# Griffin-style hybrid block on eight cores: every engine's order written out, p*v signalled by halves, key copies issued by ScalarE

**Profiler page.** The page is one execution under the profiler, slowest core; times in us unless marked ns, Lnnn a source line. Parts: engine busy times, 40 slices in busy tenths (PEclk is TensorE's granted clock), DMA queues, the critical chain, the costliest instruction groups (busy, mean ns, idle before and its releaser), DMA issues. The chain is left out here.

```text
span 512.4 us, 6356 instructions; the slowest of 8 cores (503.5 to 512.4 us)
## 1 busy us (share of the span) xinstructions
PE 463.0 (90%) x2460; PEld 390.1 (76%) x2460; DVE 353.8 (69%) x432; ACT 304.9 (59%) x379; POOL 94.6 (18%) x89
## 2 busy tenths in 40 slices
PE   4899997799989999998999999979999999588565
PEld 2789885678768899886789998857899988466454
DVE  4667677859938954296599444873993567899782
ACT  4475456946894865175848532857486238876621
...
GB/s 204 334 10 53 186 75 278 178 97 44 183 228 49 43 41 70 62 6 248 158 48 57 28 89 43 44 293 79 44 80 4 89 41 88 311 282 298 90 0 42
DMA packets 17468, 58.87 MB, mean 115 GB/s; under 512 B 2749, under 2 KB 2749, under 8 KB 17438
## 3 DMA queue, kind: packets, MB, share of 16 engines
...
HBM read 53.87 MB, written 0.72 MB: 107 GB/s over the span
## 5 line engine op out<-in xcount | busy, mean ns | idle before, releaser
L745 DVE TENSOR_TENSOR w_lo<-w_lo_f,w_hi 128x1024 fp32r<-128x1024 f32 (+2 forms) x73 | 93.0, 1294 | 24.7 <-ACT w_hi L394 24.4
L394 ACT ACTIVATE w_hi<-w_lo_f 128x1024 fp32r<-128x1024 f32 (+2 forms) x81 | 82.3, 1046 | 21.5 <-DMA w_lo_f<-in_slabs 20.9
L1216 PE MATMUL ps_x<-w_lo,h_hi 128*128 128x256 f32 x192 | 54.3, 283 | 0.0
L1217 PE MATMUL ps_x<-w_hi,h_lo 128*128 128x256 f32 x192 | 54.3, 283 | 0.0
L1215 PE MATMUL ps_x<-w_hi,h_hi 128*128 128x256 f32 x192 | 54.3, 283 | 0.0
L1152 PE MATMUL ps_a<-h_hi,w_hi 128*128 128x512 f32 x128 | 40.7, 400 | 3.3 <-DVE w_lo L745 3.3
L930 DVE TENSOR_REDUCE mx<-ps_s 128x1 f32<-128x1024 f32 x16 | 19.5, 1220 | 34.7 <-PE ps_s L1244 34.6
L558 ACT ACTIVATE probs<-ps_s,ngm 128x1024 f32<-128x1024 f32 x16 | 17.9, 1116 | 39.9 <-DVE ngm L932 39.8
L1152 PE MATMUL ps_b<-h_hi,w_hi 128*128 128x512 f32 x128 | 40.7, 399 | 0.0
L1152 PE MATMUL ps_a<-h_lo,w_hi 128*128 128x512 f32 x128 | 39.6, 390 | 0.0
L1152 PE MATMUL ps_b<-h_lo,w_hi 128*128 128x512 f32 x128 | 39.6, 390 | 0.0
...
## 6 DMA issues: line engine op xcount, KB each, us to landing
w_lo_f<-in_slabs SPq DMA_DIRECT2D x78, 512.0 KB, 6.0
...
xc<-in_x SPq DMA_DIRECT2D x2, 512.0 KB, 6.2
p_t_f<-in_x SPq DMA_DIRECT2D x2, 512.0 KB, 15.1
merge<-in_b_merge POOLq DMA_DIRECT2D x2, 512.0 KB, 9.3
...
xpad<-in_x SPq DMA_DIRECT2D x1, 512.0 KB, 5.9
```

Of the source, the lines that this page charges most:

```text
L394: nc.scalar.activation(w_hi[:, m % RING_HI, 0:width(m)], w_lo_f[:, m % RING_LO, 0:width(m)], ACT.Copy).then_inc(s_whi, 1)
L745: nc.vector.tensor_tensor(w_lo[:, m % RING_LO, 0:width(m)], w_lo_f[:, m % RING_LO, 0:width(m)], w_hi[:, m % RING_HI, 0:width(m)].bitcast(f ...
L1216: mm(dst, h_hi[:, kt, tok], wlo[:, cols], start=False, stop=False)
L1217: last = mm(dst, h_lo[:, kt, tok], whi[:, cols], start=False, stop=(kt == KT - 1))
```

**Timings so far.**

- median of three runs: 513.96 us
- profiled execution, its own time: 514.36 us
- its span, slowest core: 512.4 us (the cores: 503.5 to 512.4)
- TensorE busy: 463.0 us, 90%
- VectorE, ScalarE, GpSimd busy: 353.8, 304.9, 94.6 us
- moved by DMA: 58.87 MB

**Task.**

```
h = rms_norm(x, pre_w);  z = h @ W_in + b_in          # z: q k v f gate_A x_R gate_R mg_A mg_R
c = cumsum(log_sigmoid(f));  s[t,s] = q_t.k_s / 8 + c_t - c_s  for s <= t   (16 heads of 64)
y_A = (softmax(s) @ v * silu(gate_A)) @ W_A
xc = causal_conv4(x_R);  r, i = sigmoid(block_diag(xc) + b);  a = exp(-8 r softplus(-lam))
h_t = a h_{t-1} + sqrt(1 - a^2) (i * xc);  y_R = (h * silu(gate_R)) @ W_R
x = x + rms_norm((sigmoid(mg_A) y_A + sigmoid(mg_R) y_R) @ W_out, post_w)
```

**Modification.** All five streams are written out, call by call, with no loop over the iterations; the helpers keep their work but are cut finer. The main parts:

- Each engine has its calls in a new order, different in each iteration. TensorE's tiles, chunks and values come in pieces of one to eight 128-row steps with other work between them.
- turn_probs, p*v, probs_hi and probs_lo are called for each half of the keys. s_pv now counts halves, and the copy of the next head's first half into p_t waits for one half only.
- Key copies go into ScalarE's DMA queue, one for each half as soon as its high part is written, with one semaphore for each half.
- Waits that stood for several things are split: scores wait for their own half of the keys, w_out loads for single slabs of the last chunk instead of all four, x_own and post_w for the last readers of their buffers instead of the last gated state.
- At the start x tiles 0 and 1 are loaded ahead of pre_w and of the first slab. At the end the product with W_out changes between the two banks.

In the diff, three long dots mark what is left out; of the written-out orders the stretches are shown that the next sections speak of.

```diff
-        s_khi, s_klo, s_kdup, s_crow0, s_crow, s_qone = (sem(n) for n in (
-            "k_hi", "k_lo", "k_dup", "c_rows_0_in", "c_rows_in", "q_one"))
+        s_khi, s_klo, s_crow0, s_crow, s_qone = (sem(n) for n in (
+            "k_hi", "k_lo", "c_rows_0_in", "c_rows_in", "q_one"))
+        s_kdup = [sem(f"k_dup_{h}") for h in range(2)]
...
+                load_x(0)
+                load_x(1)
+                load_pre_w()
+                load("v", 0, 0)
+                load("v", 0, 1)
+                load_x(2)
+                load_x(3)
+                load("v", 0, 2)
+                load_x(4)
+                load("xr", 0)
+                load("k", 0)
+                load_x(5)
+                load_x(6)
+                load_x(7)
+                load("q", 0, 0)
+                load("q", 0, 1)
...
+                load("wa", 3)
+                load_x_own()
+                load("wa", 4)
+                load_w_out(2)
+                load("wa", 5)
+                load("wa", 6)
+                load("wr", 7)
+                load("wa", 7)
+                load_w_out(1)
+                load_post_w()
+                load_w_out(3)
+                store(0)
+                store(1)
                 sy.wait_ge(s_stored, 32)
...
-                def keys_other_half(i):
-                    pool.wait_ge(s_khi, 2 * i + 2)
-                    pool.dma_start(k_hi[HD:P, 0, :].bitcast(f32), k_hi[0:HD, 0, :].bitcast(f32)).then_inc(s_kdup, 16)
-                    pool.dma_start(k_hi[0:HD, 1, :].bitcast(f32), k_hi[HD:P, 1, :].bitcast(f32)).then_inc(s_kdup, 16)
...
+                gate_weights(0)
+                gate_weights(1)
+                load_merge_bias()
+                slab_lo("xr", 0)
+                load_valid()
+                slab_lo("k", 0)
+                small_loads()
+                forget_log()
...
-                x_squares(0)
-                x_root(0)
-                hi_until(0)
-                act.wait_ge(s_xn, 1)
-                nc.scalar.activation(pre_b, ps_s[:, :], ACT.Copy).then_inc(s_preb, 1)
-                x_squares(1)
-                h_high(0)
-                x_root(1)
-                hi_until(2)
-                x_squares(2)
-                x_root(2)
-                h_high(1)
...
+                def keys_other_half(i, h):
+                    rows, to = slice(h * HD, (h + 1) * HD), slice((1 - h) * HD, (2 - h) * HD)
+                    act.wait_ge(s_khi, 2 * i + h + 1)
+                    act.dma_start(k_hi[to, h, :].bitcast(f32), k_hi[rows, h, :].bitcast(f32)).then_inc(s_kdup[h], 16)
...
-                def probs_hi(u):
-                    for g in range(2):
-                        act.wait_ge(s_pt, 2 * u + g + 1)
-                        if u:
-                            act.wait_ge(s_pv, u)
-                        nc.scalar.activation(p_t[:, 4 * g:4 * g + 4, 0, :], four(turned_bank(g)), ACT.Copy).then_inc(s_phi, 1)
+                def probs_hi(u, g):
+                    act.wait_ge(s_pt, 2 * u + g + 1)
+                    if u:
+                        act.wait_ge(s_pv, 2 * u - 1 + g)
+                    nc.scalar.activation(p_t[:, 4 * g:4 * g + 4, 0, :], four(turned_bank(g)), ACT.Copy).then_inc(s_phi, 1)
 
                 def pv_half(u):
                     mine, other = (slice(0, HD), slice(HD, P)) if u % 2 == 0 else (slice(HD, P), slice(0, HD))
-                    act.wait_ge(s_pv, u + 1)
+                    act.wait_ge(s_pv, 2 * u + 2)
...
+                x_squares(0)
+                x_squares(1)
+                first_root()
+                x_squares(2)
+                x_root(0)
+                slab_hi("v", 0, 0)
+                slab_hi("v", 0, 1)
+                x_root(1)
+                copy_pre_w()
+                h_high(0)
+                slab_hi("v", 0, 2)
+                x_root(2)
...
-                a, b = HEADS - 2, HEADS - 1
-                lo_until(LAST["wr", 5])
-                row_max(a)
-                lo_until(LAST["wr", 6])
-                normalise(a)
-                u_lo(gate_a, gate_a_f, ua_hi, 2)
-                lo_until(LAST["wa", 0])
-                row_max(b)
-                probs_lo(a)
-                normalise(b)
-                lo_until(LAST["wa", 2])
-                pv_sum(a)
-                probs_lo(b)
-                lo_until(LAST["wa", 4])
-                scan_input(CT - 1)
-                lo_until(LAST["wa", 5])
-                recurrence(CT - 1)
-                states_gated(CT - 1)
-                lo_until(LAST["wa", 6])
-                pv_sum(b)
-                lo_until(LAST["wa", KT - 1])
-                last_u_lo(gate_r, gate_r_f, ur_hi, 3)
-                last_u_lo(gate_a, gate_a_f, ua_hi, 4)
...
+                slab_lo("wr", 4)
+                row_max(14)
+                normalise(14)
+                row_max(15)
+                scan_input(7)
+                heads_gated(6)
+                slab_lo("wr", 6)
+                u_low("a")
+                scan_product(7)
+                slab_lo("wa", 0)
+                scan(7)
+                w_out_lo(0)
+                states_gated(7)
+                slab_lo("wa", 2)
+                w_out_lo(1)
+                probs_lo(14, 0)
+                probs_lo(14, 1)
+                normalise(15)
+                slab_lo("wa", 4)
...
+                slab_lo("wa", 7)
+                last_u_low("a")
+                w_out_lo(4)
+                merge_r()
+                merge_a(0)
+                merge_a(1)
+                m_low(0)
+                w_out_lo(5)
+                w_out_lo(2)
+                w_out_lo(3)
+                m_low(1)
...
                 def scores(u):
                     i, h = divmod(u, 2)
+                    pe.wait_ge(s_kdup[h], 16 * (i + 1))
+                    pe.wait_ge(s_klo, 2 * i + h + 1)
                     if h == 0:
-                        pe.wait_ge(s_kdup, 32 * (i + 1))
-                        pe.wait_ge(s_klo, 2 * i + 2)
...
-                def turn_probs(u):
+                def turn_probs(u, g):
                     pe.wait_ge(s_norm, u + 1)
-                    for g in range(2):
-                        if u:
-                            pe.wait_ge(s_plo, 2 * u - 1 + g)
...
+                def pv(u, g):
+                    if g == 0:
+                        pe.wait_ge(s_vlo, (u // 4 + 1) * PAIRS)
+                        if u < HEADS - 3:
+                            pe.wait_ge(s_xrz, u // 2 + 2)
+                        if u == HEADS - 3:
+                            pe.wait_ge(s_i, CT)
+                        if u >= HEADS - 2:
+                            pe.wait_ge(s_exp, HEADS)
+                        if u % 2:
+                            pe.wait_ge(s_osum, u)
+                    pe.wait_ge(s_plo, 2 * u + g + 1)
+                    for t in range(4 * g, 4 * g + 4):
                         last = mm(pv_slot(u), v_st[:, u % 4, t, :], p_t[:, t, :, :].rearrange("p s q -> p (s q)"),
                                   start=(t == 0), stop=(t == TT - 1))
                     last.then_inc(s_pv, 1)
...
-                    turn_probs(a)
-                    pe.wait_ge(s_klo, 2 * i)
-                    tile_part("k", i, ps_b, 0, KT // 2)
-                    pe.wait_ge(s_xrz, i + 1)
-                    pv(a)
-                    turn_probs(b)
-                    tile_part("k", i, ps_b, KT // 2, KT)
-                    pv(b)
-                    if f1:
-                        chunk(f1)
-                    pe.wait_ge(s_plo, 2 * b + 2)
-                    if f2[0] == "v":
-                        values(f2[1], 0)
-                    gates(i, 0)
-                    if f1 in TURNED:
-                        turn_chunk(f1)
...
+                turn_probs(5, 0)
+                chunk("q", 1, 0, 2)
+                pv(4, 1)
+                chunk("q", 1, 2, 3)
+                gates(3, 0)
+                chunk("q", 1, 3, 4)
+                turn_probs(5, 1)
+                chunk("q", 1, 4, 8)
+                chunk("ma", 0, 0, 1)
+                pv(5, 0)
+                gates(3, 1)
+                chunk("ma", 0, 1, 5)
+                turn_chunk("q", 1)
+                pv(5, 1)
+                scores(6)
+                chunk("ma", 0, 5, 8)
+                tile_part("xr", 4, 0, 6)
...
+                branch("wr", 0)
+                pv(13, 0)
+                pv(13, 1)
+                branch("wr", 1)
+                scores(14)
+                branch("wr", 2)
+                scores(15)
+                branch("wr", 3)
+                branch("wr", 4)
+                turn_probs(14, 0)
+                branch("wr", 5)
+                turn_probs(14, 1)
...
+                w_out(0, 0, 1)
+                w_out(1, 0, 2)
+                w_out(0, 1, 3)
+                w_out(1, 2, 5)
+                w_out(0, 3, 5)
+                w_out(1, 5, 7)
+                w_out(0, 5, 8)
+                w_out(1, 7, 8)
```

2011 lines of the change are left out of this document (1388 added, 623 removed).

**Predicted.** TensorE was taken as the bound, busy 463.0 of 512.4 us, with its idle time and lower clock to win. From 514.36 us, + 4.4 - 11.7 - 8.1 gave 499.0; range 487 to 513 for 8 in 10.

**Outcome.** The kernel now needs 2.4% less time.

The changed kernel takes 501.4 us (median of four runs, 500.8 to 502.3) against 514.0 for the kernel before; the ratio is 0.9757, 95% interval 0.9722 to 0.9791. The forecast was 499.0, inside 487 to 513. The changed kernel's profiled execution took 501.2 us, its slowest core (4) 499.4.

What follows compares the result with a forecast made beforehand.

Steps and rivals of the forecast that it cites:

- Start, +4.4: Program start: first value matmul 6.9 us late behind three squares, of which 1.9 come back; loss 4.4 us after the first group.
- Middle, -11.7: Chunk runs: attention products between chunk pieces cover waits for w_lo and restore the clock; 14.2 less 2.5, gain 11.7 us.
- the ends of 0 and 17.4: Bounds of the middle's gain: nothing, or all its waits and their clock, 17.4 us.
- allowed 2.5 us for: Deduction in the middle for new short waits, from strict engine orders and nine more table loads: 2.5 us.
- Rival A: Middle: cover has no effect, as halved products bring VectorE and ScalarE work into chunk runs; 510.7 us, chance 0.16.
- rival B: Chunk runs: ScalarE becomes the bound through added table loads and DMA issues; slower, 521.7 us, chance 0.14.
- Rival C: Middle and tail: nearly all waits go, both upper ends reached; 484.9 us, chance 0.15.
- Tail, -8.1: Tail: recurrence moved earlier gives 4.0, one w_out part behind the merge 1.2, half the clock loss 2.9; gain 8.1 us.
- their excess of 4.1: Tail: time VectorE's last scan input and product lost over the usual 1.31 us each, supporting the 4.0 us gain.
- The check I had named: Tail sign: the merge comes some 8 us sooner relative to mr's last chunk.
- Costed at nothing: Key copies in ScalarE's queue (16 issues, 6.1 us, covered by idle time), GpSimd's new order, finer waits: no cost.
- rival 2 of keys_on_gpsimd: Chunk runs: ScalarE was tight and key-copy issues cost time, so returning them to GpSimd gives 497 to 499 us; no chance given.

Runs made afterwards that it cites:

- all_but_probs: Changed kernel with c rows before i*x 7, GpSimd's six tail subtractions on VectorE, x 0's root earlier, p*v 5's sum before xr 4: 494.4 us, ratio 0.9579.
- again: The changed kernel itself, unaltered, run once more beside three variants on one chip: 500.6 us, ratio 0.9717 to the kernel before.
- no_cover: Changed kernel with the second chunk of iterations 3 and 5 run as eight uninterrupted steps on TensorE: 511.9 us, ratio 0.9891 to the kernel before.
- spare_tables: Changed kernel with a tiny extra square root on ScalarE in iterations 1 to 7, forcing ten more table loads: 503.8 us, ratio 0.9772 to the kernel before.
- before_vector: Kernel before, with only the six low parts GpSimd subtracts in the tail given to VectorE: 516.1 us, ratio 1.0008.
- rows_early: Changed kernel with the c rows of heads 14 and 15 ahead of GpSimd's product i*x of iteration 7: 496.3 us, ratio 0.9636 to the kernel before.
- keys_on_gpsimd: Changed kernel with the key copies back in GpSimd's DMA queue, still one for each half: 500.5 us, ratio 0.9669 to the kernel before.

**Why the prediction was right, and where it was not.**

**Start, +4.4.** The mechanism is as worked out: x 2 was squared at 14.37 (I had 14.1), x 0 scaled from 15.84 (15.7), the first value matmul at 20.32 (20.3). The size at the end was not: when xr 0 starts only 1.6 us are left on the slowest cores (2.5 in the mean), 2.8 less than the term. I had counted to the end of the first group and no further; all_but_probs shows the same from the other side, where 4.7 us at the first matmul are 1.6 at xr 0. Which of the later waits take up the rest stays open.

**Middle, -11.7.** Measured -13.6, or about -12.5 with head 13's p*v counted alike (and 2.2 more in again), within the ends of 0 and 17.4. The chunk waits of iterations 3 and 5 are gone (longest 0.4 us) and in iteration 5 the clock is 1.00. In this execution it still fell in iteration 4, behind 2.07 us for the sum of p*v 5, which ScalarE and VectorE had behind xr 4's slabs: a short wait of the kind I allowed 2.5 us for. no_cover shows that the interleaving carries the gain, 7 to 11 us of it in two chunks; that it also brings gates, sums and scores forward was not in my sum. Rival A fails with it, rival B with spare_tables. Rival C fails in the tail.

**Tail, -8.1: the step that failed.** Measured -1.0, or about -2.1 with head 13's p*v counted alike. Two readings were wrong. I took 3.44 and 3.26 us of the earlier trace rows as what these two operations cost at this place, and their excess of 4.1 as won by moving them. The excess belongs to GpSimd's subtractions beside them, in the kernel before:

```profile
467.44 2.51 POOL L330 TENSOR_TENSOR w_lo<-w_lo_f,w_hi 128x1024 fp32r<-128x1024 f32 x1 [1.48 <-ACT w_hi L394]
470.25 3.00 POOL L330 TENSOR_TENSOR w_lo<-w_lo_f,w_hi 128x1024 fp32r<-128x1024 f32 x1 [0.30 <-ACT w_hi L394]
```

VectorE's two ended 1.1 us behind these, and take 1.22 each in before_vector, without them. In the changed kernel, moved up, input and product took 1.2 us each, and the scan (4.47 for 2.29) and the gated states (2.42 for 0.29) lost 4.3 us in their stead. And I did not follow who then stands behind the scan: head 14's low parts, so that TensorE's 6.54 us ahead of a wa slab came back as 6.84 ahead of p*v 14. The clock gave nothing either: the windows of the changed kernel lose (0.07 + 0.20 + 0.11) x 25 = 9.5 us from 425 to 500, where before the one from 476 to 498 lost 8.6. The check I had named, the merge 8 us sooner relative to mr's last chunk, gives 1.8: from the chunk's first matmul to the merge it is 57.9 us before (430.21 to 488.12) and 56.1 after (419.67 to 475.76). I had named a wait of several us as what would make me wrong, but put it between the scores of 14 and 15, where it is 0.85 (2.53 in rows_early).

**Costed at nothing.** The key copies showed no cost in the rows; whether ScalarE's 16 issues cost time stays open with rival 2 of keys_on_gpsimd. But GpSimd's order of i*x 7 ahead of the c rows, which I did not look at, cost 3.9 us ahead of scores 14, and of the kernel 4.3 us by the medians and 2.5 by the tail's rows (rows_early): a DMA moved behind a 2.4 us operation that itself waits for a sigmoid.

So 499.0 against 501.4 is close by luck: a tail term 7.1 us too good was met by a start 2.8 and a middle 1.9 us too bad, or, with p*v 13 counted alike, 6.0, 2.8 and 0.8.
